# A mixture-of-experts block: each expert but the last done in two loops, with the activations of all its blocks kept in between

### Which function is being tuned?

```python
def hier_moe(x, w_group, b_group, w_router, b_router, w_gate, w_up, w_down):
    ...
    # gate: per token, nonzero for the top 2 of 8 experts inside its top group
    y = jnp.zeros_like(xt)
    for gi in range(N_GROUPS):
        h = (jax.nn.silu(jnp.einsum('td,edf->tef', xt, w_gate[gi]))
             * jnp.einsum('td,edf->tef', xt, w_up[gi]))
        y = y + jnp.einsum('tef,efd->td', h * gate[:, gi, :, None], w_down[gi])
    return y.reshape(b, s, d)
...
x = layer_norm(ALPHA * x + ffn, ln2_g[l], ln2_b[l])
```

### Which lines change?

For every expert but the last, the loop over blocks becomes two. The first does gate, up, folds, select and turn for all blocks, and VectorE writes each block's activations into `h_blocks`. The second, per block, transposes the place, multiplies by down and scatters; the scatter of the block before goes on between the halves of down for the second tile, and the block's own scatter into the first tile follows its down product. GpSimd first makes all picks of the expert and the first pick of the next, then the places. `h_blocks` takes the space of the second layer norm's rows, which are read later, by ScalarE's queue after its last `ye_hi`; and the mean of the first tile becomes a separate reduction.

```diff
@@ SyncE
                         if k == HALVES:
                             sp.wait_ge(gained, TILES)
-                            for which, row in enumerate((ln2_g, ln2_b)):
-                                for q in range(QUARTERS):
-                                    sp.dma_start(ln2_rows[...], ...).then_inc(ln2_landed, 16)
@@ GpSimd, expert e
                 with pool.Fori(0, nb) as b:
                     n = g0 + b
                     pool.wait_ge(xg_filled, n + 1)
...
                         ins = g.tensor_scalar(pick[:, t, :], slot_now, pick_rank[:, t:t + 1], None, ALU.is_equal)
                     ins.then_inc(picked, 1)
+                ends = g0 + nb
+                pool.wait_ge(xg_filled, ends + 1)
+                pool.wait_ge(picked, ends + e + 1)
...
+                g.tensor_copy(slot_now, slot_no[:, 0:BLOCK])
+                g.tensor_copy(pick_rank[:, :], rank_of[:, :, bass.ds(e + 1, 1)].rearrange("p t a -> p (t a)")
+                              ).then_inc(next_step, 1)
+                pool.wait_ge(next_step, e + 1)
...
+                for t in range(TILES):
+                    ins = g.tensor_scalar(pick[:, t, :], slot_now, pick_rank[:, t:t + 1], None, ALU.is_equal)
+                ins.then_inc(picked, 1)
+                pool.wait_ge(picked, ends + e + 2)
...
+                with pool.Fori(0, nb) as b:
+                    n = g0 + b
                     pool.wait_ge(place_turned, n + 1)
+                    g.tensor_copy(slot_now, slot_no[:, bass.ds(b * BLOCK, BLOCK)])
+                    g.tensor_copy(pick_rank[:, :], rank_of[:, :, bass.ds(e, 1)].rearrange("p t a -> p (t a)"))
                     g.tensor_copy(pick_gate[:, :], gate_of[:, :, bass.ds(e, 1)].rearrange("p t a -> p (t a)")
                                   ).then_inc(gate_step, 1)
                     pool.wait_ge(gate_step, n + 1)
                     for t in range(TILES):
                         ins = g.tensor_scalar(place[:, t, :, :], ...)
                     ins.then_inc(placed, 1)
@@ ScalarE
                     a.copy(xg, ps[:, 2, :]).then_inc(xg_ready, 1)
+                act.wait_ge(h_ready, g0 + nb)
+                with act.Fori(0, nb) as b:
+                    n = g0 + b
+                    a.copy(hT.rearrange("p c n -> p (c n)"), h_blocks[:, bass.ds(b * P, P)]).then_inc(h_now, 1)
                     act.wait_ge(placeT_ready, n + 1)
                     act.wait_ge(y_filled, n + 1)
                     a.activation(ye_hi, ps[:, 1, :], ACT.Copy, scale=slot_gate).then_inc(ye_hi_ready, 1)
+            act.wait_ge(h_now, g0)
+            for which, row in enumerate((ln2_g, ln2_b)):
+                for q in range(QUARTERS):
+                    act.dma_start(ln2_rows[...], ...).then_inc(ln2_landed, 16)
@@ VectorE
+            def take_sums(t, count):
+                dve.wait_ge(sum_added, count + 1)
+                dve.wait_ge(sum_filled, count)
+                v.tensor_tensor(acc[:, t, :], ps[:, 4:8, :].rearrange("p j f -> p (j f)"), acc[:, t, :], ALU.add
+                                ).then_inc(sum_added, 1)
...
+            def take_y(nb, g0):
+                with dve.Fori(0, nb) as b:
+                    n = g0 + b
                     dve.wait_ge(sum_filled, n * 2 + 2)
+                    dve.wait_ge(place_turned, n + 2)
+                    v.tensor_copy(slot_gate, ps[:, 0, TILES * P:TILES * P + 1])
+                    v.tensor_scalar(placeT[:, :, :], ...).then_inc(placeT_ready, 1)
+                    take_sums(1, n * 2 + 2)
                     dve.wait_ge(ye_hi_ready, n + 2)
                     v.scalar_tensor_tensor(out=ye_lo, ...).then_inc(ye_split, 1)
+                    take_sums(0, n * 2 + 3)
+            with dve.Fori(1, EXPERTS - 1) as e:
+                nb, g0 = make_h(e)       # gate, up, silu, h_blocks, tokens of the next block
+                take_y(nb, g0)
@@ second layer norm
+                if t == 0:
+                    dve.wait_ge(sum_added, g0 * 2 + 3)
+                    step(v.tensor_reduce(small[:, 0:1], acc[:, 0, :], axis=AX, op=ALU.add))
+                else:
+                    dve.wait_ge(final_filled, 1)
+                    step(v.tensor_tensor_reduce(out=acc[:, 1, :], ...))
@@ TensorE, expert e
                 with pe.Fori(0, nb) as b:
                     n = g0 + b
+                    pe.wait_ge(xeT_ready, n + 1)
+                    gate_or_up(e, 0, gate_begun, gate_filled)
+                    pe.wait_ge(ye_split, g0 + 1)
+                    gate_or_up(e, 1, up_begun, up_filled)
+                    folded(n, 0, 0, gate_sb, gateT_filled)
+                    pe.wait_ge(picked, n + (e + 3))
+                    select()
+                    folded(n, 1, 3, up_sb, upT_filled)
+                    pe.wait_ge(xg_ready, n + 2)
+                    turn_selected()
+                def scatter_first(n):
                     pe.wait_ge(sum_added, n * 2 + 2)
+                    pe.wait_ge(ye_hi_ready, n + 1)
                     scatter(0, ye_hi, 4, True)
+                    pe.wait_ge(ye_split, n + 1)
                     scatter(0, ye_lo, 4, False).then_inc(sum_filled, 1)
+                def scatter_second(n):
                     pe.wait_ge(sum_added, n * 2 + 3)
                     scatter(1, ye_hi, 4, True)
                     scatter(1, ye_lo, 4, False).then_inc(sum_filled, 1)
...
+                pe.wait_ge(h_ready, g0 + nb)
+                with pe.Fori(0, nb) as b:
+                    n = g0 + b
                     pe.wait_ge(placed, n + 1)
...
                     ins.then_inc(place_turned, 1)
+                    pe.wait_ge(h_now, n + 1)
+                    down_product(e, lambda: scatter_second(n))   # between the halves of down
                     pe.wait_ge(placeT_ready, n + 1)
+                    scatter_first(n + 1)
```

More of the change, by code:

```diff
@@ L198, in build @@
                                     .rearrange("p (w n) -> p w n", w=2) for j in range(2))
+        h_blocks = reg_q[:, 3072:4096]
         last_rows = reg_q[:, 2048:2560]
@@ L271, in build @@
         pick_step = sem("pick_step")
+        next_step = sem("next_step")
+        h_now = sem("h_now")
+        pe_past = sem("pe_past")
         gate_step = sem("gate_step")
@@ L527, in _ @@
                             sp.wait_ge(gained, TILES)
-                            for which, row in enumerate((ln2_g, ln2_b)):
-                                for q in range(QUARTERS):
-                                    sp.dma_start(ln2_rows[q * BLOCK:(q + 1) * BLOCK, which, :],
-                                                 row[:, q * QD:(q + 1) * QD].broadcast_to([BLOCK, QD])).then_inc(ln2_landed, 16)
                             sp.wait_ge(blocks_ready, 1)
@@ L647, in _ @@
                 g0 = pool.value_load(blocks[0:1, bass.ds(e + EXPERTS, 1)], min_val=0, max_val=64)
+                pool.wait_ge(xg_filled, g0 + 2)
+                pool.sem_inc(pool_past, 1)
                 with pool.Fori(0, nb) as b:
@@ L651, in _ @@
                     pool.wait_ge(xg_filled, n + 1)
-                    pool.wait_ge(route_ready, 1)
+                    pool.wait_ge(picked, n + e + 1)
+                    pool.sem_inc(pool_past, 1)
                     g.tensor_copy(slot_now, slot_no[:, bass.ds(b * BLOCK, BLOCK)])
@@ L664, in _ @@
                                   ).then_inc(gate_step, 1)
-                    pool.wait_ge(route_ready, 2)
                     pool.wait_ge(gate_step, n + 1)
+                    pool.sem_inc(pool_past, 1)
                     for t in range(TILES):
@@ L677, in _ @@
             g0 = pool.value_load(blocks[0:1, 2 * EXPERTS - 1:2 * EXPERTS], min_val=1, max_val=64)
-            pool.wait_ge(xg_filled, g0 + 1)
+            pool.wait_ge(placed, g0)
             pool.sem_inc(pool_past, 1)
             step(g.tensor_copy(slot_now, slot_no[:, 0:BLOCK]))
-            for t in range(TILES):
-                ins = g.tensor_scalar(pick[:, t, :], slot_now, rank_last[t], None, ALU.is_equal)
-            ins.then_inc(picked, 1)
             tokens = pick_rank[:, :].bitcast(i32)
@@ L880, in _ @@
                     a.activation(ye_hi, ps[:, 1, :], ACT.Copy, scale=slot_gate).then_inc(ye_hi_ready, 1)
+            g0 = act.value_load(blocks[0:1, 2 * EXPERTS - 1:2 * EXPERTS], min_val=1, max_val=64)
+            act.wait_ge(h_now, g0)
+            for which, row in enumerate((ln2_g, ln2_b)):
+                for q in range(QUARTERS):
+                    act.dma_start(ln2_rows[q * BLOCK:(q + 1) * BLOCK, which, :],
+                                  row[:, q * QD:(q + 1) * QD].broadcast_to([BLOCK, QD])).then_inc(ln2_landed, 16)
             act.wait_ge(ln2_landed, 16 * 2 * QUARTERS)
@@ L1157, in _, with make_h @@
             dve.wait_ge(blocks_ready, 1)
-            with dve.Fori(0, EXPERTS - 1) as e:
+            def take_sums(t, count):
[3 more added lines that the diff above has]
+                                ).then_inc(sum_added, 1)
+            def make_h(e):
```

(72 more changed lines are left out.)

### What did one profiled run look like?

One profiled execution on the slowest core, in us unless ns is written; L12 is line 12 of the kernel. 1 busy time (PEld: TensorE's weight loads), 2 busy tenths in 40 slices (PEclk: granted clock), 3 DMA queues, 4 the chain that ended last, 5 costly groups with the idle time before them and its releaser, 6 DMA issues.

```text
span 1314.8 us, 21464 instructions
## 1 busy us (share of the span) xinstructions
PE 1081.3 (82%) x8213; PEld 594.2 (45%) x8213; DVE 580.6 (44%) x816; ACT 311.5 (24%) x525; POOL 167.7 (13%) x391
## 2 busy tenths in 40 slices
PE   7999999999989776668877976896667776668986
PEld 7998889777844222223322432242222222223442
DVE  5443555665365333224423543252223343224565
ACT  5433476884151000001100110111000100001122
POOL 2000023341021101000100111010000010000110
PEclk9999999999989888889988998898888898888998
DMA  9665554546889999999999999999999999998796
GB/s 353 177 202 187 184 169 161 208 145 236 348 320 429 428 427 428 427 428 428 426 428 429 426 426 429 427 427 428 428 428 426 428 429 428 425 429 365 313 427 287
DMA packets 63738, 471.43 MB, mean 359 GB/s; under 512 B 9396, under 2 KB 9492, under 8 KB 38704
## 3 DMA queue, kind: packets, MB, share of 16 engines
q1 hardware_dynamic: 61872, 464.42, 86.4%
q0 software_dynamic: 1232, 4.31, 0.9%
q10 hardware_dynamic: 560, 1.59, 0.4%
HBM read 467.78 MB, written 2.41 MB: 358 GB/s over the span
## 4 chain that ended last, share of the span: by engine, by line
DMA 50%; PE 45%; ACT 2%; DVE 2%; issue 1%; ACTq 0%; POOL 0%; DVEq 0%; POOLq 0%
DMA ring<-in_w_up 29%; DMA ring<-in_w_gate 22%; PE ps L1573 9%; PE ps L1295 8%; PE ps L1297 7%; PE ps L1296 7%; PE ps L1584 4%; PE ps L1533 2%; PE ps L1563 2%; PE ps L1556 1%; PE ps L1328 1%; PE ps L1336 1%; PE ps L1354 1%; PE ps L1539 1%; PE ps L1439 0%
## 5 line engine op out<-in xcount | busy, mean ns | idle before, releaser
L1573 PE MATMUL ps<-ring,reg_q 128*32 128x512 f32 x2144 | 315.3, 723 | 185.9 <-DMA ring<-in_w_gate 95.5
L1573 PEld LDWEIGHTS ps<-ring,reg_q 128*32 128x32 f32 x2144 | 76.0, 121 | 409.1 <-issue 245.6
L1164 DVE COPY reg_q<-ps 128x512 f32<-128x512 f32 x36 | 38.0, 1056 | 476.5 <-PE ps L1573 476.5
L945 DVE TENSOR_TENSOR ring_r<-ring,ring_r 128x2048 fp32r<-128x2048 f32 x52 | 119.2, 2306 | 44.8 <-ACT ring_r L745 44.7
L1295 PE MATMUL ps<-reg_t_r,ring_r 128*128 128x256 f32 x416 | 120.4, 290 | 1.4 <-DVE ring_r L945 1.4
L1296 PE MATMUL ps<-reg_x_r,ring_r 128*128 128x256 f32 x416 | 117.6, 283 | 0.0
L1297 PE MATMUL ps<-reg_t_r,ring_r 128*128 128x256 f32 x416 | 117.6, 283 | 0.0
L1584 PE MATMUL ps<-ring,work 128*32 128x512 f32 x1008 | 115.8, 595 | 1.1
L745 ACT CAST ring_r<-ring 128x2048 fp32r<-128x2048 f32 x52 | 98.1, 1902 | 32.1 <-DMA ring<-in_w_in 31.1
L663 POOL COPY pick_gate<-work 128x2 f32 x36 | 6.7, 187 | 695.3 <-PE ps L1619 693.8
L873 ACT COPY reg_q<-ps 128x512 f32<-128x512 f32 x36 | 37.8, 1049 | 230.0 <-PE ps L1573 230.0
(11 more groups left out here) (266 smaller groups left out, 1394.8 us busy)
## 6 DMA issues: line engine op xcount, KB each, us to landing
ring<-in_w_gate SPq DMA_DIRECT2D x64, 2048.0 KB, 38.5
ring<-in_w_down SPq DMA_DIRECT2D x54, 2048.0 KB, 40.5
ring<-in_w_up SPq DMA_DIRECT2D x53, 2048.0 KB, 40.4
ring<-in_w_in SPq DMA_DIRECT2D x36, 1024.0 KB, 5.2
reg_v<-in_w_up SPq DMA_DIRECT2D x11, 2048.0 KB, 40.3
reg_v<-in_w_down SPq DMA_DIRECT2D x10, 2048.0 KB, 40.7
ring<-in_w_out SPq DMA_DIRECT2D x16, 1024.0 KB, 5.2
reg_v<-ext_dram POOLq DMA_DIRECT2D x8, 512.0 KB, 6.7
```

The lines of the kernel that those rows point to most:

```text
L945: v.tensor_tensor(lo_part(i), raw_part(i), hi_part(i).bitcast(f32), ALU.subtract).then_inc(part_split, 1)
L1164: v.tensor_copy(gu_turned[:, 1], ps[:, 1, :].rearrange("p (m c) -> p m c", c=FC)).then_inc(up_sb, 1)
L1573: ins = p.matmul(ps[q * BLOCK:(q + 1) * BLOCK, m, :], xeT[:, 2 * h + c, q * BLOCK:(q + 1) * BLOCK], w[:, c * 4 + q, :], start=h == 0 and c ...
```

### How fast was the old version?

| what | value |
|---|---|
| median of three runs | 1319.59 us |
| profiled execution, its own time | 1316.46 us |
| its span in the trace | 1314.8 us |
| busy: TensorE, VectorE, ScalarE, GpSimd | 1081.3, 580.6, 311.5, 167.7 us |
| read from memory | 467.78 MB |
| queue of SyncE (the weights) | 86.4% of 16 DMA engines' span |
| blocks of all experts but the last | 36 in 31 experts |
| adding one tile's scattered sums (L1168, L1186; VectorE) | 2275 and 2282 ns, 36 times each |
| one block from gate to the next gate, TensorE never waiting | 16.84 us (1205.13 to 1221.97) |
| gate and up of that block, no weights awaited | 6.87 us |
| down product of that block | 3.64 us |

### What did the forecast say?

Weights bind until about 1205 us, then TensorE; 8.5 + 3 + 7 + 4 - 1 = 21.5 us, taken as 18 us for overlap, gave 1338 us, between 1325 and 1347 us (slower 0.87).

### What happened to the run time?

New time over old: 1.0254, so slower.

The changed kernel takes 1351.14 us (median of four runs, 1348.17 to 1354.83), against 1318.82 us before: 1.0254 times as long, 95% interval 1.0238 to 1.027, or 32.3 us. The profiled execution took 1351.45 us, its span is 1349.5 us.

A forecast was written before the change was run, and what follows sets the result against it.

The forecast's parts named there:

- some waits would overlap: Over the whole kernel: waits summing to 21.5 us would partly coincide, so 18 us was taken.
- the reads' landing: In the tail: layer norm rows read after the last ye_hi, 2.6 us to land; 4 us with issues and separate mean.
- The stretch: TensorE's end, a three-block expert and one block each of the next two: bare chains 8.5, gate waits 3, places 7 us.
- The bare chain behind each down product: After each down product the first tile's scatter waits for ye_hi and ye_lo: 1.7 us a block, five blocks, 8.5 us.
- Two gate products waiting for their own tokens: In the first loop the next gate waits for two VectorE passes and the handover: 1.6 us, twice, 3 us.
- The first place of each expert: Made only after the next pick, so TensorE waits 2 to 2.5 us in three experts: 7 us.
- the weights set the pace: Until about 1205 us: a block's 16.84 us of TensorE fits under 29 us of weights; order costs or gives nothing.
- The 1 us to be gained from moving the reads away from the beginning: At the start: reading the layer norm's rows later frees about 1 us.
- The DMA idle time: At the three-block expert: some 13 us lost, setting nothing; rival: earlier release regains most, about 1312 us (faster 0.09).
- the stretch is set by TensorE: After about 1205 us: TensorE busy 14.97 of 15 and 19.97 of 20 us; the change removes none of its work.

### Why was the prediction wrong?

The forecast was slower, at 1338 us within 1325 to 1347; it came to 1351.14. The direction and the place (TensorE's last stretch and the tail, not the weights) were right; one term was four times too small. Besides, 3.5 us had been taken off the sum of 21.5 because some waits would overlap, and no overlap was found: the two costly parts, 19.5 and 18.3 us alone, came to 38.5 us together.

**The main cause.** Two parts of the change make the loss. The rows of the second layer norm, 0.5 MB in eight reads, were moved from the beginning of the experts to behind the last one, where they share the DMA engines with the last expert's weights. And the scatter of a block was put right behind its own down product, where TensorE waits for ScalarE and VectorE. The kernel before with only the late reads took 1337.6 us (+19.5); with only the scatter moved 1336.3 us (+18.3, of which 4.5 are a delayed beginning that this kernel has and the changed one has not); with both 1357.3 us. The changed kernel with the reads put back at their old time took 1338.4 us instead of 1351.1. The rest of the change, the two loops above all, nearly cancels: against the kernel with both parts the stretch grew by 6.5 us and the tail shrank by 5.3.

**The step that failed: the reads' landing.** The prediction gave the tail 4 us, for the issues, the landing and a separate mean together, and took for the landing the 2.6 us that such a read took before the change. That row was from 378 us, where the DMA engines were about to run idle (0.47 busy at 380 to 384 us). At the end they are full with queued weights, and 16.2 us passed from the first issue to the use of the rows. The tail grew by 16.3 us: 13.7 of VectorE's idling, and 2.6 that stay when the reads are put back (the first tile's mean is now a pass of 2.28 us on its own). The same reads of 64 KB took longer because of what else the engines held (their size was not varied): in the kernel before with four late reads instead of eight 12.7 us passed instead of 20.3, which is 1.9 us for each read. The profile counts 384 more packets on ScalarE's queue for the eight reads, 3 for each read and DMA engine. With the eight reads alone late, 392 packets of SyncE's queue ran beside these 384, one for one, and the 24 small packets of an engine took 16.3 us. The records of that trace show weight packets of 16 KB that take 0.62 us and row packets of 2 KB that take 0.09. Estimated from these: 3 x (0.62 + about 0.06) is 2.0 us a read, if each small packet waits for one of weights. The Trainium skill ("DMA: Bandwidth & Descriptors", "Queues, rings and completion order") says that each engine goes round between its queues one packet at a time; the trace agrees in the turns, 392 to 384. The size of a turn differs: the page's typical packet of 9 to 17 descriptors would bundle a read's rows, while here each 2 KB piece took its turn by itself.

**The stretch: near in sum, wrong in its parts.** Predicted were 18.5 us, measured 16.8; that the sums are so near is luck, as two terms were too large and two were missing.
- The bare chain behind each down product was taken as 1.7 us, five times, since an addition of sums (2.28 us) stood ahead of it. But that addition begins 1.3 us before the down product ends, so 1.1 us of waiting is left, and the fifth was bare before too: 4.4 us in the stretch, not 8.5.
- Two gate products waiting for their own tokens were to cost 3 us and cost 1.51 each: right.
- The first place of each expert was to cost 7 us, as it would be made after the next pick. GpSimd runs one block ahead, and had it ready some 10 us early or more in all three experts; TensorE waits 0.42 us there, for the activations. 1.3 us in all: this term was wrong.
- Two terms were missing. At a crossing to the next expert 1.3 to 1.4 us of issuing are exposed, 2.7 us in two, where before, with a down product of 3.6 us just ahead, TensorE did not stand still; the kernel before with only the scatter moved has the same two waits. And TensorE's granted clock fell to half three times behind waits, 5.0 us against 1.3 in the same stretch before.
- The five items make 16.4 us, less 2.1 that the stretch before lost itself (0.85 us for weights and the 1.3): 14.3 of 16.8. Of the other 2.5 us, 1.4 are the scatter behind down, which takes 1.08 us behind its wait instead of 0.74, four times; about 1 us is not traced.

**Where nothing happened.** Up to 1190 us the waits are as long, but the weights set the pace, 29 us an expert; the stretch began 1.6 us later, all of it from ahead of the experts. The 1 us to be gained from moving the reads away from the beginning was not seen: with the reads alone moved, the time from SyncE's seventh half to the stretch was 828.4 us against 828.2.

**The DMA idle time was no prize.** The earlier release of gate and up made the weights' traffic end some 5 us before that of the kernel with only the two costly parts. But the stretch is set by TensorE, as the prediction said (it waits for weights nowhere in it after the change), and the gain showed only as rows that landed sooner.

### What carries over to other kernels?

A landing time read from a trace holds only for the load of the engines at that moment: before a small read is moved, look at the DMA share where it will be issued, and count its packets, since here each took its turn with a large one of the stream beside it (0.68 us). When a loop is cut in two, list the chains that the second half of each iteration had hidden; where one engine sets the end, what is left of each becomes a wait of that engine, and short waits can cost more through the clock behind them (three of eight did here). Idle time of DMA engines beside a TensorE that never waits was no gain to be had by itself.

### What did the runs show of the hardware that I had not expected?

Eight reads of 64 KB on a second queue took 16.2 to 21.1 us from first issue to use beside a full stream of 16 KB packets, one small packet for each large one, while the stream itself fell from 426 to 346 GB/s. Waits as short as 1.1 to 1.5 us were followed by passages at half the granted clock that cost 1.6 to 1.7 us each (5.34 us for 3.64 at 1201 us), though not each time: behind the 1.51 us wait at 1215.91 us the same product ran at full speed. With the waits filled, two of three such passages vanished, and the third, behind a crossing that was not filled, stayed. The runs of the kernel with unfilled waits lay between 1332.9 and 1343.2 us, those with filled ones between 1336.4 and 1339.6; whether the clock makes that spread was not tested. What decides whether a given wait is followed by half speed stays open.
